# A decoder trunk: who sums the modulation pieces of the first blocks, VectorE alone or VectorE and TensorE

### What is the reference?

```python
c_act = jax.nn.silu(c)                                  # c: (1, 2048)
mod = (c_act @ w_ada[0] + b_ada[0])[:, None, :]         # w_ada[0]: (2048, 6 * 2048)
sh_a, sc_a, g_a, sh_m, sc_m, g_m = jnp.split(mod, 6, axis=-1)
h = x * (1.0 + sc_a) + sh_a
q, k, v = jnp.split(h @ w_qkv, 3, axis=-1)
```

### What does the change do?

Each of the second to fourth ranges gave its pieces 4 and 6 to TensorE. Now VectorE takes all 16 pieces of these ranges; the first range keeps its three TensorE pieces (2, 6 and 10). The waits of the loads on `piece_taken` and `ada_added` follow from `PE_PIECES`.

```diff
@@ -40,7 +40,7 @@
-PE_PIECES = [2, 6, 10] + [KT * j + n for j in (1, 2, 3) for n in (4, 6)]
+PE_PIECES = [2, 6, 10]
 BY_PE = len(PE_PIECES)
@@ -1791,8 +1791,6 @@
                 first_turn(j)
                 half_subtile(4 * j - 2)
                 half_subtile(4 * j - 1)
-                for n in (4, 6):
-                    sum_piece(KT * j + n)
                 keep_pace(j - 1, 20)
                 sum_end(j)
                 keep_pace(j - 1, 10)
```

### What does the profiler show before the change?

How to read it: one execution, slowest core, us unless ns; L and a number is a source line. 1 busy time by engine, 2 the same in 40 slices (tenths; PEclk the granted TensorE clock), 3 DMA queues, 4 the chain that set the end, 5 groups by cost and what they waited for, 6 DMA issues and landing times.

```text
span 2242.1 us, 26127 instructions
## 1 busy us (share of the span) xinstructions
PE 2186.4 (98%) x10144; PEld 1811.8 (81%) x10144; DVE 1657.1 (74%) x1755; ACT 986.7 (44%) x1338; POOL 34.2 (2%) x53
## 2 busy tenths in 40 slices
PE   6999999999999999999999999999999999999997
PEld 6878888877888888888887788777888888888885
DVE  6889888787997797888786877576664555464557
ACT  1134544446433443443443655546433534443442
POOL 0001000000000000000000000000000000000000
PEclk9999999999999999999999999999999999999999
DMA  9999888877999999999986644366666666667673
GB/s 360 385 332 336 319 324 298 298 247 252 365 368 322 349 372 326 332 384 348 323 296 202 188 145 127 112 208 197 225 219 219 210 235 200 214 221 226 219 226 109
DMA packets 262592, 596.43 MB, mean 266 GB/s; under 512 B 13426, under 2 KB 14788, under 8 KB 262468
## 3 DMA queue, kind: packets, MB, share of 16 engines
q1 hardware_dynamic: 254800, 579.45, 74.5%
q10 hardware_dynamic: 7668, 15.30, 2.1%
HBM read 592.60 MB, written 2.10 MB: 265 GB/s over the span
## 4 chain that ended last, share of the span: by engine, by line
PE 89%; DVE 7%; ACT 1%; issue 1%; DMA 1%; ACTq 0%; DVEq 0%; SPq 0%; POOL 0%; POOLq 0%
PE pair L1624 25%; PE pair L1626 25%; PE pair L1625 25%; DVE acc L881 3%; DVE w_lo L866 1%; PE pair L1883 1%; PE pair L1885 1%; PE pair L1884 1%; PE turn L1518 1%; PE pair L1644 1%; PE turn L1957 1%; PE turn L1938 1%; PE pair L1646 1%; PE pair L1645 1%; ACT work L637 1%
## 5 line engine op out<-in xcount | busy, mean ns | idle before, releaser
L866 DVE TENSOR_TENSOR w_lo<-raw,w_hi 128x1024 fp32r<-128x1024 f32 x712 | 852.5, 1220 | 242.8 <-ACT w_hi L504 237.2
L504 ACT ACTIVATE w_hi<-raw 128x1024 fp32r<-128x1024 f32 x712 | 727.2, 1058 | 629.9 <-PE pair L1626 306.4
L1624 PE MATMUL pair<-w_hi,h_hi 128*128 128x512 f32 x1456 | 581.1, 399 | 1.5 <-DVE w_lo L866 0.8
L1626 PE MATMUL pair<-w_hi,h_lo 128*128 128x512 f32 x1456 | 568.6, 391 | 0.0
L1625 PE MATMUL pair<-w_lo,h_hi 128*128 128x512 f32 x1456 | 567.6, 390 | 0.0
L1624 PE MATMUL pair<-w_hi,f_hi 128*128 128x512 f32 x1056 | 414.3, 392 | 0.1
L1626 PE MATMUL pair<-w_hi,f_lo 128*128 128x512 f32 x1056 | 411.6, 390 | 0.0
L1625 PE MATMUL pair<-w_lo,f_hi 128*128 128x512 f32 x1056 | 411.3, 389 | 0.0
L894 DVE SCALAR_TENSOR_TENSOR acc<-ada_w,cvec,acc 128x1024 f32<-128x1024 f32 x300 | 383.9, 1280 | 2.0 <-DVE x L1252 0.9
L1624 PEld LDWEIGHTS pair<-w_hi,h_hi 128*128 128x128 f32 x1456 | 273.7, 188 | 58.2 <-issue 2.3
L1626 PEld LDWEIGHTS pair<-w_hi,h_lo 128*128 128x128 f32 x1456 | 273.4, 188 | 58.0
(11 more groups left out here) (188 smaller groups left out, 1652.2 us busy)
## 6 DMA issues: line engine op xcount, KB each, us to landing
ada_w<-in_w_ada_dram SPq DMA_DIRECT2D x320, 512.0 KB, 6.1
raw<-in_w_up_dram SPq DMA_DIRECT2D x128, 1024.0 KB, 6.0
raw<-in_w_down_dram SPq DMA_DIRECT2D x128, 1024.0 KB, 5.3
raw<-in_a_w_qkv_dram SPq DMA_DIRECT2D x48, 1024.0 KB, 7.6
ada_f<-in_w_ada_dram SPq DMA_DIRECT2D x44, 512.0 KB, 11.4
raw<-in_b_w_qkv_dram SPq DMA_DIRECT2D x20, 1024.0 KB, 5.2
raw<-in_a_w_o_dram SPq DMA_DIRECT2D x16, 1024.0 KB, 6.1
raw<-in_b_w_o_dram SPq DMA_DIRECT2D x16, 1024.0 KB, 5.2
```

Of the source, the lines that this page charges most:

```text
L504: act.activation(w_hi[:, (b.n * SUB + n) % SPLITS], raw[:, slot, k:k + 2], ACT.Copy).then_inc(hi_ready, 1)
L866: dve.tensor_tensor(w_lo[:, slot, k:k + 2], raw[:, slot, k:k + 2], w_hi[:, (b.n * SUB + n) % SPLITS].bitcast(F32), ALU.subtract).then_inc( ...
L1624: pe.matmul(o, hi[:, kt, at], w[:, k], start=kt == 0, stop=False)
L1626: mm = pe.matmul(o, lo[:, kt, at], w[:, k], start=False, stop=kt == KT - 1)
```

### How fast was the old version?

| | before |
|---|---|
| median of 3 runs | 2245.18 us (2242.73 to 2245.6) |
| profiled execution | 2243.97 us, span 2242.1 us |
| TensorE (PE) busy | 2186.4 us, 98% |
| VectorE (DVE) busy | 1657.1 us, 74% |
| ScalarE (ACT) busy | 986.7 us, 44% |
| chain that ended last: TensorE, VectorE | 89%, 7% |
| chain that ended last: line 881 (VectorE, `acc`) | 3% |

### Did it help?

Slower: a run takes 0.54% more time than it did.

| | before | after |
|---|---|---|
| median of 5 runs each | 2243.99 us (2242.73 to 2245.6) | 2255.56 us (2255.18 to 2256.12) |
| profiled execution | 2243.97 us, span 2242.1 us | 2255.18 us, span 2253.3 us |
| TensorE busy | 2186.4 us | 2175.5 us |
| VectorE busy | 1657.1 us | 1664.7 us |

The kernel became slower: the ratio is 1.0054, with a 95% interval of 1.0044 to 1.0065, or 11.6 us. VectorE has 7.6 us more of busy time (1664.7 - 1657.1). The other 4 us are not busy time of VectorE.

The account below looks back on a forecast made before the run. The prediction took VectorE's accumulations to bound the first blocks and TensorE to be the limit from about 127 us. It added 8.3 us for accumulations and 4 us for slow sums, about 12 us, giving 2257 us, range 2251 to 2262.

Parts of the forecast that it names:

- Six accumulations at 1.39 us add 8.3 us: Second to fourth ranges: two more VectorE accumulations in each, six at 1.39 us, put 8.3 us on the chain of waits.
- Nothing is won by taking the pieces' one-column matmuls from TensorE: Three changed ranges: the 3.63 us of one-column matmuls removed per range are off the chain, so nothing is won back.
- The loads keep VectorE supplied: Changed ranges: loads are queued far enough ahead for VectorE to find its pieces ready, and only get more time.
- The later blocks take over the delay undiminished: From about 127 us on TensorE is the limit, so a later start of those blocks comes out at the end undiminished.
- An idle time of about 7 us: Ahead of the closing sum: pacing matmuls end about 3.6 us earlier, sum comes 2.8 us later; idle 0.7 becomes about 7 us.
- Slow sums add 4.9 us, of which 4 were counted: Three closing sums: each falling from 1.96 to 3.58 us adds 1.6 us, 4.9 us in all; the forecast counted 4.
- granted clock of 0.78 between 120 and 127 us: Kernel before, 120 to 127 us: mean granted clock already 0.78, cited with the cost of TensorE's longer idle time.
- The way to the other side: buffers freed sooner win the 8.3 us back: VectorE's extra turns free buffers sooner and in order; DMA and later blocks win back 8.3 us, ending at 2245 us.
- 2257 us: Whole kernel: predicted time after the change, range 2251 to 2262 us, with chance 0.93 for slower by over 0.2%.

### Why was the prediction right, and where its sizes were off?

**Main cause.** The change put six more accumulations on the chain that holds up all later work, and they cost about 8.3 us of the 11.6 us. An accumulation is VectorE's multiplication of one piece of the modulation weights and its addition to `acc`. They start 1.39 us apart, one after the other, and TensorE's closing sum, 16 matmuls of one column that add `acc` over its partitions, waits for the last. With TensorE's clock held up by 120 pacing matmuls (matmuls whose result nobody uses) ahead of each of three sums in place of 40, the changed kernel still took 2252.6 us, 8.6 us more than before; 0.8 us of that are pacing matmuls that ran over. With the six accumulations left out of it, it took 2248.03 us, 7.5 us less than the changed kernel's 2255.56 us, although VectorE then waited 1.2 us for a load.

**Second cause.** The other 3 us are TensorE's clock. Without its own pieces and with a later sum to wait for, TensorE was idle for 9.5 to 10.0 us ahead of each of three closing sums. The granted clock fell from 1.00 to 0.50 (from 2.4 to 1.2 GHz) in that time, and the sums took 3.59 us in place of 1.96 us. With 120 pacing matmuls in place of that idle time the clock stayed at 1.00 and the sums took 1.95 us or less, with all six accumulations still on VectorE; with the six left out and TensorE idle for 6.4 to 7.7 us, the sums took 3.6 us again. So it is the idle time, and not VectorE's load. The kernel before, with only its pacing matmuls ahead of the sums removed, took 2247.86 us, 3.9 us more, with sums of 3.54 us; there the clock had fallen by the end of the pieces' one-column matmuls in two of three ranges, and nothing brought it back before the sum. The Trainium skill (TensorE: Matmul & The Clock Gate, section What's actually happening) says that "the default state is throttled, and activity releases the throttle". The trace agrees ahead of the sums: 0.50 after the idle time, 1.00 where 120 pacing matmuls filled it. In another place being busy was not enough: the last section has 0.50 with TensorE busy without a gap.

Point by point:

- *Six accumulations at 1.39 us add 8.3 us.* Right. The range that has two more accumulations and no slow sum inside it became 2.73 us longer.
- *Nothing is won by taking the pieces' one-column matmuls from TensorE.* Right. They ran beside VectorE's accumulations, and their time became idle time.
- *The loads keep VectorE supplied.* Right. In the changed kernel the profile puts no wait of VectorE in the second to fourth ranges down to a load. The one wait of 0.52 us there stands in the kernel before as well, with 0.51 us.
- *The later blocks take over the delay undiminished.* Right. The next block starts 11.43 us later (152.03 against 140.60 us), and the span is 11.2 us longer.
- *An idle time of about 7 us.* Too small: it was 9.5 to 10.0 us. The estimate moved the pacing matmuls forward but left them their old duration of 6.34 us. Straight behind matmuls of 512 columns they took 4.62 us, and in the second range they began 0.7 us earlier than the estimate has it. It also went by the second range's 0.7 us of idle time alone; in the third and fourth TensorE had been idle for 1.6 and 2.0 us.
- *Slow sums add 4.9 us, of which 4 were counted.* This is the term that was mis-sized. The three sums did cost 1.63 us each, but the net is 3.0 us. The last range gave 1.85 us back, since its matmuls with the weights started at full clock. In the kernel before, they had started at half, with 0.43 us from one to the next in place of 0.23 us. The prediction had no reason from its rows for leaving out 0.9 us, and it did not name the place where time came back, so it is in part luck that its total of about 12 us is close to the 11.6 us measured. The granted clock of 0.78 between 120 and 127 us, which it gave as a sign, was none for the sums: the sum in that stretch ran at 1.00, and the clock fell behind it.
- *The way to the other side: buffers freed sooner win the 8.3 us back.* It did not happen. VectorE had not been short of pieces: in the kernel before too the profile puts none of its waits in these ranges down to a load.
- *2257 us.* Of the 1.4 us over the measured 2255.56 us, 1.2 us lie in the starting point: the prediction counted from 2245.18 us, the median of three runs, and five runs give 2243.99 us.

### What carries over to other kernels?

Before work is taken from an engine with slack and given to the one on the chain, count what each instruction costs on the chain and what it costs on the other engine: here 1.39 us against nothing, six times. Matmuls that only fill time are tuned to the length of a wait, so when a change lengthens the wait, they have to be counted again: 40 matmuls that left 0.7 us idle in the second range left 9.5 us after the change. More filling gives the clock back but not the accumulations, and filling that runs over holds up the sum itself, as it did by 0.8 us in one range.

### What had not been expected of the hardware

TensorE can be busy and still lose its clock. In the kernel before, the 32 one-column matmuls of a range's two pieces kept it busy for 3.46 of 3.46 us, and the pacing matmuls straight behind them ran at a mean granted clock of 0.73:

```profile
51.04:54.50 3.46, 3.46 (x33) 3.46 (x31) 2.85 (x3) 0.00 (x0) 0.00 (x0) 1.00 1.05 386
54.53:60.87 6.34, 6.34 (x42) 6.15 (x41) 5.82 (x6) 0.00 (x0) 0.00 (x0) 0.73 1.05 386
```

Cut finer, the second stretch has a granted clock of 0.50 from 56.5 to 58.5 us, with TensorE busy for all 2.00 us, and 1.00 again from 59.5 us. The 40 pacing matmuls took 6.34, 6.32 and 6.34 us in the three ranges of the kernel before, and 4.62 us in each range of the changed kernel, where they follow matmuls of 512 columns. They also took 4.62 us in each range of the changed kernel without the six accumulations, where VectorE has no more to do than before. With the pacing matmuls taken out of the kernel before, one range's 32 one-column matmuls lost the clock themselves and took 4.76 us in place of 3.63 us. So TensorE's share of the pieces had a cost in clock of its own, one that the kernel before absorbed in TensorE's slack.
